# HGRN's 16 chunk score products issued between the k-steps of one cross-attention memory unit in place of in one run

## The chip, the cores and the metric

The kernel runs on the 8 cores of one Trainium2 chip, two dies of four cores (0 to 3, 4 to 7). Every core runs the same program on its own 128 of the 1024 tokens, and none waits for another. The time is the device time in microseconds (us) of the slowest core. Each core has a matrix engine (TensorE, PE in the profile, with its weight loads as PEld), a vector engine (DVE), a scalar engine (ACT), a GpSimd engine (POOL) and a queue that issues transfers (SP). Each engine works through its own list of instructions in the order written, and the lists meet at semaphores.

## The reference, cut to what matters

One decoder layer: a combined projection, four token mixers side by side (FoX attention, Mamba-2, GLA, HGRN2), their output projection, a cross-attention over 256 memory tokens, and a gated MLP with a short convolution. The change touches two pieces: the intra-chunk scores of HGRN2 (chunks of 16 tokens, 4 heads) and the key half of the memory projection.

```python
def chunked_gated_linear_attention(q, k, v, log_decay, chunk):      # HGRN: chunk = 16
    ...
    att = jnp.where(causal, jnp.einsum('bnihd,bnjhd->bnhij', q_dec, k_inv), 0.0)
    o = jnp.einsum('bnhij,bnjhv->bnihv', att, v)
    ...
    o = o + jnp.einsum('bnihd,bnhdv->bnihv', q_dec, s_in)

def memory_cross_attention(h, mem_n, w_q, w_kv, w_o, q_norm, k_norm):
    ...
    k, v = jnp.split(mem_n @ w_kv, 2, axis=-1)                      # mem_n: 256 x 1024, w_kv: 1024 x 2048
    k = rms_norm(k.reshape(b, m, XA_HEADS, XA_HEAD_DIM), k_norm)
```

## The kernel before, in words

The order on every engine is written out by hand. The large projections are done with numbers split in two: `split_matmuls` (L1772 to L1774) makes three products of a high and a low part for each k-step of 128 rows. GpSimd makes the two parts of each weight tile (`split`, L1459 and L1461 in the profile) in two slots that take turns, so that the split of unit u+2 waits until the TensorE has done with unit u.

**The memory units.** The memory projection is cut into 16 units of 1024 x 128 columns. Unit u below 8 makes the keys: 8 k-steps of three products with 256 columns into PSUM bank u % 2, which ACT then copies out (L758). These units depend on little, and serve as filling between the small, dependent products of the four mixers. Where they stand is set by the table `FILL`: before a mixer stage of a name, `kv(name)` issues as many of the next units as the table says, and the same calls stand in ACT's list for the copies. The mixers' own order is the list of calls at the end of `pe_mixers` (L699 on).

**The stages around the change.** After unit 1 come FoX's scores for its first two batches of keys, `scores(0, 0)` and `scores(0, 1)` (L592, 12 products that the profile shows as 24, since a float32 product is two matmuls there). Then `h_att` (L623 to L630): 16 HGRN score products, one for each of 8 chunks and 2 pairs of heads, with 128 x 128 weights and 32 columns (L629, 32 in the profile), all into bank 2. It waits for the decayed queries (DVE, `att_ready`) and keys (ACT, `h_kn`), and its last product raises `att`. Then `scores(0, 2)`, which waits until DVE has taken the first batch out (`biased`, L961), unit 2, and `h_out` (L634, L635, L646), which reads the masked scores and waits for them (`att_m`). DVE masks them at L1031, after both batches of `biased` and ahead of the third (L966) and of the key maximum (L976 to L978). After `h_out` stand unit 3, the sum of squares of the HGRN output `y_ms(0)` (L696), the turned maxima (L599), unit 4 and GLA's scores (L653).

Of the kernel before, what the change touches and what calls it, by code (L numbers as in the profile page):

```python
# [27 lines left out]
KT = D // P  # L28
# [20 lines left out]
NG, NH = OWN // CH_GLA, OWN // CH_HGRN  # L49
# [3 lines left out]

FILL = {"keys": 1, "states": 1, "h_att": 0, "h_out": 1, "h_ms": 1, "g_att": 1, "g_out": 1, "g_ms": 1, "s_att": 1, "s_out": 1, "s_ms": 1,
        "fox_rows": 1, "fox_v": 1, "fox_ms": 1, "q_norm": 1, "probs": 2, "probs2": 0}
BATCHES = ((0, 3), (3, 6), (6, 8))

KV_LATE = sum(FILL[stage] for stage in ("q_norm", "probs", "probs2"))  # L60

# [84 lines left out]
def build_program(nc):  # L146
# [7 lines left out]
    with ExitStack() as ctx:  # L154
# [3 lines left out]
        def E(name):  # L158
            if name not in sems:
                sems[name] = ctx.enter_context(nc.semaphore(name))  # L160
            return sems[name]
# [66 lines left out]
        HKN, HQX, HATT = take("h_keys", [P, 2, NH, P]), take("h_qx", [P, 2, NH, 2, CH_HGRN]), take("h_att", [P, 4, P])  # L228
# [35 lines left out]
        PS = [PSUM[:, 512 * i:512 * i + 512] for i in range(8)]  # L264
# [26 lines left out]
        def w_split(w):  # L291

            return (E("w_lo"), (3, 4, 5)[w]) if w < 3 else (E("w_split"), w - 2)
# [107 lines left out]
        def pe_rest(pe, split_matmuls):  # L401
# [8 lines left out]
            for g in range(3):  # L410
# [5 lines left out]
                for j in range(2):  # L416
# [14 lines left out]
                    if g == 0 and j == 1:  # L431

                        pe.wait_ge(E("k_sq"), 2)
                        pe.wait_ge(E("k_ln"), 4)
                        pe.matmul(PS[7][:, 0:2 * NO], B64, S[:, 2, 0:2 * NO], start=True, stop=True).then_inc(E("ms"), 1)
            pe_mixers(pe, split_matmuls)

        def late_pool(pool, split):
# [20 lines left out]
        def pe_mixers(pe, split_matmuls):  # L459
            n_kv = [0]  # L460

            def kv(stage):

                for u in range(n_kv[0], min(n_kv[0] + FILL[stage], N_KV)):
                    n_kv[0] += 1
                    s = u % 2
                    pe.wait_ge(*w_split(W_KV + u))
                    if u == 0:
                        pe.wait_ge(E("m_lo"), KT)
                    if u < KT:  # L470
                        if u == 1:
                            pe.wait_ge(E("m_rs"), 1)
                        if u >= 2:

                            pe.wait_ge(E("kv_out"), u if u == KT - 1 else u - 1)
                        if u == KT - 1:

                            pe.wait_ge(E("m_rs"), 2)
                            for m in range(2):
                                mm = pe.transpose(PS[0][:, P * m:P * m + P], RM[:, P * m:P * m + P], IDN)  # L480
                            mm.then_inc(E("rm_tr"), 1)
                        for k in range(KT):
                            w = slice(P * k, P * k + P)
                            mm = split_matmuls(PS[s][:, 0:N_MEM], WH[:, s, w], WL[:, s, w], MTH[:, k, :], MTL[:, k, :], k == 0, k == KT - 1)
                    else:

                        v, q = divmod(u - KT, KT // 2)
                        if q == 0:
                            pe.wait_ge(E("kv_out"), KT + v)
                            pe.wait_ge(E("rm_t"), 1)  # L490
                        for k in range(2 * q, 2 * q + 2):
                            c = slice(512 * (k % 2), 512 * (k % 2) + 512)
                            for m in range(2):
                                w = slice(P * m, P * m + P)
                                mm = split_matmuls(PS[m], MTH[:, k, w], MTL[:, k, w], WH[:, s, c], WL[:, s, c], k == 0, k == KT - 1)
                    mm.then_inc(E("kv_mm"), 1)
# [17 lines left out]
            for h in range(4):  # L514
                mm = pe.matmul(PS[2 + h // 2][:, NO * (h % 2):NO * (h % 2) + NO], CON[0:64, C_SEL.start + P * h:C_SEL.start + P * h + P],
                               GROW[:], start=True, stop=True)
# [4 lines left out]
            for i, (s, t0, t1) in enumerate(TGROUPS):  # L521
                pe.wait_ge(*((E("rows_out"), i + 1) if i < 4 else (E("t_act"), i - 3)))
                if i == 4:
                    kv("keys")
                if s == "gk":
                    pe.wait_ge(E("ga_kend"), 1)
                for t in range(t0, t1):
                    mm = pe.transpose(PS[4 + i % 4][:, P * (t - t0):P * (t - t0) + P], tsource[s][:, P * t:P * t + P], IDN)
                mm.then_inc(E("t_tr"), 1)

            pe.wait_ge(E("t_dve"), 1)
            for j in range(2):
                mm = pe.transpose(PS[4][:, P * j:P * j + P], own_x(j, 1, 1 + OWN), IDN)
# [5 lines left out]
            for t in range(NPT):  # L539
                r = rows(t)  # L540
                for h in range(4):
                    pe.matmul(PS[2][32 * h:32 * h + 32, 0:64], KTOK[0:r, 2, t, 32 * h:32 * h + 32], VT[0:r, 1, t, 64 * h:64 * h + 64],
                              start=t == 0, stop=t == NPT - 1)
            for f in range(2):
                for t in range(NPT):
                    r = rows(t)
                    for hh in range(2):
                        o, v = slice(64 * hh, 64 * hh + 64), P * f + 64 * hh
                        mm = pe.matmul(PS[2][o, 64 + 64 * f:128 + 64 * f], KTOK[0:r, f, t, o], VT[0:r, 2, t, v:v + 64],
                                       start=t == 0, stop=t == NPT - 1)  # L550
# [3 lines left out]
            for t in range(NPT):  # L554
                r = rows(t)
                for g in range(2):
                    o = slice(64 * g, 64 * g + 64)
                    mm = pe.matmul(PS[3][o, 0:P], BTOK[0:r, t, o], XTOK[0:r, t, P * g:P * g + P], start=t == 0, stop=t == NPT - 1)
# [5 lines left out]
            for g in range(2):  # L564
                o = slice(64 * g, 64 * g + 64)
                pe.matmul(PS[5][o, 0:P], KROW[0:1, 3 * P + 64 * g:3 * P + 64 * g + 64], KROW[0:1, 4 * P + P * g:4 * P + P * g + P],
                          start=True, stop=True)
            for h in range(4):
                pe.matmul(PS[4][32 * h:32 * h + 32, 0:64], KROW[0:1, 2 * P + 32 * h:2 * P + 32 * h + 32], VROW[0:1, 64 * h:64 * h + 64],
                          start=True, stop=True)  # L570
            for f in range(2):
                for hh in range(2):
                    at = P * f + 64 * hh
                    mm = pe.matmul(PS[4][64 * hh:64 * hh + 64, 64 + 64 * f:128 + 64 * f], KROW[0:1, at:at + 64],
                                   VROW[0:1, 256 + at:256 + at + 64], start=True, stop=True)
            mm.then_inc(E("states"), 1)

            def scores(p, b):

                i, (t0, t1) = 3 * p + b, BATCHES[b]  # L580
                if i == 0:
                    pe.wait_ge(E("q_norm"), 1)
                    pe.wait_ge(E("k_norm"), 2)
                    pe.wait_ge(E("s2"), 6)
                elif i == 4:
                    pe.wait_ge(E("normed"), 2)
                elif i >= 2:
                    pe.wait_ge(E("biased"), i - 1)
                for t in range(t0, t1):
                    for hh in range(2):  # L590
                        r, at = slice(64 * hh, 64 * hh + 64), NO * (t - t0)
                        mm = pe.matmul(score_bank(i, hh)[:, at:at + NO], K[r, p, P * t:P * t + P], ow(f"fq{p}")[r, :], start=True, stop=True)  # L592
                mm.then_inc(E("scored"), 1)
# [26 lines left out]
                if p == 1:  # L620
                    mm.then_inc(E("y_mm"), 1)

            def h_att():  # L623
                pe.wait_ge(E("att_ready"), 1)
                pe.wait_ge(E("h_kn"), 2 * NH)
                for f in range(2):
                    for n in range(NH):
                        at = 32 * (NH * f + n)
                        mm = pe.matmul(PS[2][:, at:at + 32], HKN[:, f, n, :], HQX[:, f, n, :, :], start=True, stop=True)  # L629
                mm.then_inc(E("att"), 1)  # L630

            def read_out(bank, at, s2, sb, q):

# [59 lines left out]
            def y_ms(j):  # L693
# [3 lines left out]
                  .then_inc(E("y_ms"), 1)  # L697

            kv("states")  # L699
            scores(0, 0)  # L700
            scores(0, 1)
            kv("h_att")
            h_att()
            scores(0, 2)
            kv("h_out")
            h_out()
# [38 lines left out]
        def act_mixers(act, link):  # L745
            n_kv = [0]

            def kv(stage):

                for u in range(n_kv[0], min(n_kv[0] + FILL[stage], N_KV)):  # L750
                    n_kv[0] += 1
# [1227 lines left out]
```

## Time and profile before

| | |
|---|---|
| runs (3), slowest core | 503.09, 545.73, 503.96 us; median 503.96 us |
| the profiled execution | 503.09 us |
| its span on the slowest core (core 3) | 501.3 us, so 1.8 us lie around it |
| its spans on the 8 cores | 481.8 to 501.3 us |

The profile's rows are of core 3 unless they name another core. Start times are us from the span's start. "PEclk" is the clock that TensorE was granted, as a share of 2.4 GHz: 1.00 is 2.4 GHz and 0.50 is 1.2 GHz. A matmul's own duration holds its way through the array; the distance between starts is what it costs in a run.

### The profile page before, as it was taken

Reading aid. Unit: us, or ns where it says so; the run is one execution under the profiler, and the core shown is the slowest. Engines: PE = TensorE matmul, PEld = TensorE weight load, DVE = VectorE, ACT = ScalarE, POOL = GpSimd, SP = SyncE. Lnnn points to the kernel's source line nnn. Section 1 sums busy time; section 2 is a strip of 40 time slices with the busy share of each in tenths; the row PEclk is TensorE's granted clock in tenths of the full one; section 3 lists DMA queues with packets and bytes.
Section 4 is the critical chain, followed back from the end, with each engine's and each line's share of the span. In section 5 each row is a group of like instructions: output and inputs, shape, how many; then the busy total and the mean of one; then the engine's idle time right before and its main releaser. Section 6 shows DMA issues by size and latency. Waiting matters only on the chain.

```text
span 501.3 us, 8330 instructions; the slowest of 8 cores (481.8 to 501.3 us)
## 1 busy us (share of the span) xinstructions
PE 480.9 (96%) x3442; PEld 431.1 (86%) x3442; DVE 283.6 (57%) x532; ACT 161.4 (32%) x298; POOL 122.6 (24%) x90
## 2 busy tenths in 40 slices
PE   4999999999999999999998999998999999989996
PEld 2666788889899999988986899968999999989885
DVE  3783899982444005597466444562245555587773
ACT  5741534322054025460131333332131111102662
POOL 0045043300523222432866211610200000091000
PEclk9999999999999999997999999998888888877888
DMA  7795011108921121411323158831999888886931
GB/s 204 235 312 191 1 42 44 42 1 247 266 75 43 43 68 47 139 45 43 119 93 126 43 151 272 269 108 39 290 339 328 269 239 253 238 252 184 315 112 42
DMA packets 22165, 77.32 MB, mean 154 GB/s; under 512 B 2606, under 2 KB 3248, under 8 KB 22128
## 3 DMA queue, kind: packets, MB, share of 16 engines
q1 hardware_dynamic: 21952, 76.79, 49.6%
q8 instruction: 27, 0.44, 0.4%
q14 instruction: 10, 0.08, 0.0%
q10 hardware_dynamic: 144, 0.00, 0.0%
q0 software_dynamic: 32, 0.00, 0.0%
HBM read 76.26 MB, written 0.52 MB: 153 GB/s over the span
## 4 chain that ended last, share of the span: by engine, by line
PE 88%; DVE 6%; DMA 2%; issue 1%; ACT 1%; SPq 1%; DVEq 0%; ACTq 0%
PE psum L1172 17%; PE psum L1772 15%; PE psum L1774 15%; PE psum L1773 15%; PE psum L1083 8%; PE psum L1855 4%; DMA ring<-xT 2%; PE psum L618 1%; PE psum L1158 1%; PE psum L1140 1%; PE psum L1097 1%; PE psum L406 1%; PE psum L592 1%; DVE g_qx L950 1%; PE psum L1792 1%
## 5 line engine op out<-in xcount | busy, mean ns | idle before, releaser
L1459 POOL TENSOR_SCALAR w_hi<-ring 128x1024 fp32r<-128x1024 f32 x28 | 31.3, 1117 | 195.8 <-PE psum L1774 119.5
L1461 POOL TENSOR_TENSOR w_lo<-ring,w_hi 128x1024 fp32r<-128x1024 f32 x28 | 70.3, 2512 | 2.3
L1772 PE MATMUL psum<-x_hi,w_hi 128*128 128x512 f32 x128 | 52.7, 411 | 8.1 <-DVE w_lo L1603 7.4
L1172 PE MATMUL psum<-gained,more_ring 128*128 128x128 f32 (+1 forms) x384 | 53.7, 313 | 2.0 <-DVEq L1343 2.0
L1172 PEld LDWEIGHTS psum<-gained,more_ring 128*128 128x128 f32 x384 | 53.0, 228 | 2.2 <-DVEq L1343 2.2
L1772 PE MATMUL psum<-w_hi,x_hi 128*128 128x256 f32 x192 | 54.2, 282 | 0.0
L1773 PE MATMUL psum<-w_lo,x_hi 128*128 128x256 f32 x192 | 53.6, 279 | 0.0
L1774 PE MATMUL psum<-w_hi,x_lo 128*128 128x256 f32 x192 | 53.6, 279 | 0.0
L1774 PE MATMUL psum<-x_hi,w_lo 128*128 128x512 f32 x128 | 51.1, 399 | 0.0
L1773 PE MATMUL psum<-x_lo,w_hi 128*128 128x512 f32 x128 | 51.1, 399 | 0.0
L1172 PE MATMUL psum<-gained,ring 128*128 128x130 f32 (+1 forms) x320 | 43.4, 308 | 0.0
L1172 PEld LDWEIGHTS psum<-gained,ring 128*128 128x128 f32 x320 | 43.0, 223 | 0.0
L1772 PEld LDWEIGHTS psum<-x_hi,w_hi 128*128 128x128 f32 x128 | 24.4, 190 | 18.0 <-DVE w_lo L1603 7.4
L1772 PEld LDWEIGHTS psum<-w_hi,x_hi 128*128 128x128 f32 x192 | 36.1, 188 | 0.3 <-issue 0.2
L1773 PEld LDWEIGHTS psum<-w_lo,x_hi 128*128 128x128 f32 x192 | 36.1, 188 | 0.3 <-issue 0.2
L1774 PEld LDWEIGHTS psum<-w_hi,x_lo 128*128 128x128 f32 x192 | 36.1, 188 | 0.0
L1774 PEld LDWEIGHTS psum<-x_hi,w_lo 128*128 128x128 f32 x128 | 24.3, 190 | 5.9
L1773 PEld LDWEIGHTS psum<-x_lo,w_hi 128*128 128x128 f32 x128 | 24.4, 191 | 5.6 <-issue 0.2
L386 DVE SCALAR_TENSOR_TENSOR mem_lo<-ring,params,mem_hi 128x256 fp32r<-128x256 f32 x8 | 5.8, 797 | 30.6 <-ACT mem_hi L313 30.6
L1374 POOL TENSOR_SCALAR down_hi<-ring 128x1024 fp32r<-128x1024 f32 x4 | 4.3, 1074 | 75.6 <-DMA ring<-wall 75.6
L1261 ACT ACTIVATE conv<-gate,params 128x128 f32<-128x128 f32 x22 | 10.9, 494 | 36.4 <-DVE gate L1340 36.4
L1855 PE MATMUL psum<-x_gain,ring 128*128 128x130 f32 (+1 forms) x192 | 21.8, 275 | 0.0
(356 smaller groups left out, 960.5 us busy)
## 6 DMA issues: line engine op xcount, KB each, us to landing
ring<-wall SPq DMA_DIRECT2D x96, 512.0 KB, 5.5
more_ring<-wall SPq DMA_DIRECT2D x36, 512.0 KB, 6.2
ring<-xT SPq DMA_DIRECT2D x7, 512.0 KB, 6.7
ring<-wall SPq DMA_DIRECT2D x2, 384.0 KB, 8.6
const<-consts SPq DMA_DIRECT2D x1, 646.5 KB, 11.1
x_own<-xown SPq DMA_DIRECT2D x1, 532.0 KB, 9.3
ring<-xT SPq DMA_DIRECT2D x2, 256.0 KB, 4.5
out<-out_sb SPq DMA_DIRECT2D x2, 256.0 KB, 2.4
```

The source lines that it names most:

```text
L386: dve.scalar_tensor_tensor(MTL[:, k, :], quad(slot(R_MEM + j))[:, c, :], par(P_MEM, k), MTH[:, k, :].bitcast(F32), ALU.mult, ALU.subtract)\
L406: mm = pe.matmul(PS[4 + j], B64, KSQ[:, j // 2, 512 * (j % 2):512 * (j % 2) + 512], start=True, stop=True)
L592: mm = pe.matmul(score_bank(i, hh)[:, at:at + NO], K[r, p, P * t:P * t + P], ow(f"fq{p}")[r, :], start=True, stop=True)
L1083: mm = pe.matmul(tail_bank(n)[:, 0:NO], weights(ring + n)[:, k, :], rhs(k), start=i == 0, stop=i == KT - 1)
L1172: mm = pe.matmul(tail_bank(i)[:, 0:NO - c0], weights(R_UP + i)[:, k, :], HX[:, k, c0:NO], start=k == 0, stop=k == KT - 1)
L1261: act.activation(FY[:, f % 2, 0:OWN], FG[:, f % 2, 2:NO], ACT.Identity, scale=PAR[:, P_FW.start + 3 * f + 2:P_FW.start + 3 * f + 3], bias= ...
L1459: pool.tensor_scalar(hi, slot(ring), 1.0, 1.0, ALU.mult, ALU.mult).then_inc(E("w_rounded"), 1)
L1461: pool.tensor_tensor(lo, slot(ring), hi.bitcast(F32), ALU.subtract).then_inc(E("w_split"), 1)
L1772: pe.matmul(out, hi_w, hi_x, start=first, stop=False, **form)
L1773: pe.matmul(out, hi_w, lo_x, start=False, stop=False, **form)
L1774: return pe.matmul(out, lo_w, hi_x, start=False, stop=last, **form)
L1855: mm = pe.matmul(own_bank(m)[:, 0:n], weights(R_OWN + m)[:, k, :], XO[:, k, lead:NX], start=k == 0, stop=k == KT - 1)
```

## The change

`kv` takes a function `between` and calls it after each of the first seven k-steps of a key unit. `h_att` becomes such a function: after k-steps 0 to 4 it issues three products each, after k-step 5 the sixteenth, after k-step 6 none. The waits for `att_ready` and `h_kn` now stand after k-step 0, and `att` is raised by the sixteenth product, two k-steps ahead of the unit's end. The table moves unit 2 from the place ahead of `h_out` to that of `h_att`, on TensorE and, by the same table, on ACT. No product is added or removed, and no transfer, bank or buffer changes.

```diff
-FILL = {"keys": 1, "states": 1, "h_att": 0, "h_out": 1, "h_ms": 1, "g_att": 1, "g_out": 1, "g_ms": 1, "s_att": 1, "s_out": 1, "s_ms": 1,
+FILL = {"keys": 1, "states": 1, "h_att": 1, "h_out": 0, "h_ms": 1, "g_att": 1, "g_out": 1, "g_ms": 1, "s_att": 1, "s_out": 1, "s_ms": 1,
...
-            def kv(stage):
+            def kv(stage, between=None):
...
                             mm = split_matmuls(PS[s][:, 0:N_MEM], WH[:, s, w], WL[:, s, w], MTH[:, k, :], MTL[:, k, :], k == 0, k == KT - 1)
+                            if between and k < KT - 1:
+                                between(k)
...
-            def h_att():
-                pe.wait_ge(E("att_ready"), 1)
-                pe.wait_ge(E("h_kn"), 2 * NH)
-                for f in range(2):
-                    for n in range(NH):
-                        at = 32 * (NH * f + n)
-                        mm = pe.matmul(PS[2][:, at:at + 32], HKN[:, f, n, :], HQX[:, f, n, :, :], start=True, stop=True)
-                mm.then_inc(E("att"), 1)
+            def h_att(k):
+
+                if k == 0:
+                    pe.wait_ge(E("att_ready"), 1)
+                    pe.wait_ge(E("h_kn"), 2 * NH)
+                for i in range(3 * k, min(3 * k + 3, 2 * NH)):
+                    f, n = divmod(i, NH)
+                    mm = pe.matmul(PS[2][:, 32 * i:32 * i + 32], HKN[:, f, n, :], HQX[:, f, n, :, :], start=True, stop=True)
+                    if i == 2 * NH - 1:
+                        mm.then_inc(E("att"), 1)
...
-            kv("h_att")
-            h_att()
+            kv("h_att", h_att)
```

On TensorE the list from the end of FoX's first scores (L592) up to the start of unit 2 and its first k-step reads, before:

```order
1107 L592 MATMUL psum<-own,fox_k 128x130 [waits s2,k_norm,q_norm]
1108 L592 MATMUL psum<-own,fox_k 128x130 x11
1109 L629 MATMUL psum<-h_qx_63,h_keys_62 128x32 [waits h_kn,att_ready]
1110 L629 MATMUL psum<-h_qx_63,h_keys_62 128x32 x15
1111 L592 MATMUL psum<-own,fox_k 128x130 [waits biased]
1112 L592 MATMUL psum<-own,fox_k 128x130 x3
1113 L1772 MATMUL psum<-mem_hi_49,w_hi 128x256 [waits kv_out,w_split]
```

The same place in the changed kernel, where L594 is the FoX score, L632 the HGRN score, and L1775 to L1777 the three products of a k-step:

```order
1107 L594 MATMUL psum<-own,fox_k 128x130 [waits s2,k_norm,q_norm]
1108 L594 MATMUL psum<-own,fox_k 128x130 x11
1109 L1775 MATMUL psum<-mem_hi_49,w_hi 128x256 [waits kv_out,w_split]
1110 L1776 MATMUL psum<-mem_lo_50,w_hi 128x256
1111 L1777 MATMUL psum<-mem_hi_49,w_lo 128x256
1112 L632 MATMUL psum<-h_qx_63,h_keys_62 128x32 [waits h_kn,att_ready]
1113 L632 MATMUL psum<-h_qx_63,h_keys_62 128x32 x2
1114 L1775 MATMUL psum<-mem_hi_49,w_hi 128x256
```

The run of 16 is gone, and unit 2 has moved ahead of the third batch of FoX scores. The unit's end in the changed kernel, from its sixth k-step to `h_out` (L638):

```order
1130 L1775 MATMUL psum<-mem_hi_49,w_hi 128x256
1131 L1776 MATMUL psum<-mem_lo_50,w_hi 128x256
1132 L1777 MATMUL psum<-mem_hi_49,w_lo 128x256
1133 L632 MATMUL psum<-h_qx_63,h_keys_62 128x32
1134 L1775 MATMUL psum<-mem_hi_49,w_hi 128x256
...
1140 L594 MATMUL psum<-own,fox_k 128x130 [waits biased]
1141 L594 MATMUL psum<-own,fox_k 128x130 x3
1142 L638 MATMUL psum<-own,h_s2_77 64x1 [waits h_qe,att_m]
```

Between the sixteenth HGRN product and `h_out` stand two k-steps and four FoX scores; before it was four FoX scores and the whole unit.

## Rows read from the trace of the kernel before

**Rows 1.** Spans and mean granted clock of the cores
```profile
core 1: 499.7 us, clock 0.932
core 2: 501.3 us, clock 0.932
core 3: 501.3 us, clock 0.932
```

**Rows 2.** Chain that ended last, from the page, shares of the span
```profile
PE 88%; DVE 6%; DMA 2%; issue 1%; ACT 1%; SPq 1%; DVEq 0%; ACTq 0%
```

**Rows 3.** Timeline of TensorE, core 3: start, us, instructions, idle before
```profile
223.34 1.61 PE L592 MATMUL psum<-own,fox_k 64*128 64x130 f32 x24
224.88 3.76 PE L629 MATMUL psum<-h_qx,h_keys 128*128 128x32 f32 x32
229.76 1.24 PE L592 MATMUL psum<-own,fox_k 64*128 64x130 f32 x8 [1.13 <-DVE probs_t L961]
...
231.52 0.41 PE L1774 MATMUL psum<-mem_hi,w_lo 128*128 128x256 f32 x1
...
235.36 0.39 PE L1774 MATMUL psum<-mem_hi,w_lo 128*128 128x256 f32 x1
...
235.83 0.28 PE L1774 MATMUL psum<-mem_hi,w_lo 128*128 128x256 f32 x1
236.04 0.29 PE L634 MATMUL psum<-own,h_s 64*64 64x1 f32 x4
...
237.76 0.38 PE L1772 MATMUL psum<-mem_hi,w_hi 128*128 128x256 f32 x1
237.98 0.28 PE L1773 MATMUL psum<-mem_lo,w_hi 128*128 128x256 f32 x1
238.10 0.28 PE L1774 MATMUL psum<-mem_hi,w_lo 128*128 128x256 f32 x1
...
240.58 0.28 PE L1774 MATMUL psum<-mem_hi,w_lo 128*128 128x256 f32 x1
...
241.13 0.60 PE L599 MATMUL psum<-const,key_max 128*65 128x128 f32 x4
...
245.08 0.47 PE L1772 MATMUL psum<-mem_hi,w_hi 128*128 128x256 f32 x1
245.39 0.28 PE L1773 MATMUL psum<-mem_lo,w_hi 128*128 128x256 f32 x1
```

**Rows 4.** Windows, core 3: busy us by engine (instructions), PEclk, DMA share, GB/s
```profile
228.40:228.80 0.40, 0.23 (x3) 0.12 (x2) 0.37 (x3) 0.00 (x0) 0.00 (x0) 0.95 0.51 82
228.80:235.50 6.70, 5.74 (x29) 5.51 (x30) 6.34 (x15) 0.00 (x0) 0.00 (x0) 0.50 0.21 73
268.60:270.70 2.10, 0.07 (x1) 0.00 (x0) 1.51 (x3) 0.42 (x1) 1.79 (x2) 1.00 0.77 250
```

**Rows 5.** Windows of other cores, same columns: core 2, then core 6
```profile
228.80:235.50 6.70, 6.08 (x48) 5.37 (x48) 5.99 (x15) 0.38 (x1) 0.72 (x1) 0.75 0.12 42
225.00:229.00 4.00, 4.00 (x39) 3.88 (x35) 3.83 (x6) 0.00 (x0) 2.54 (x2) 0.89 0.01 2
```

**Rows 6.** Timeline of TensorE on core 2, the same three places
```profile
224.53 3.76 PE L629 MATMUL psum<-h_qx,h_keys 128*128 128x32 f32 x32
234.54 0.29 PE L634 MATMUL psum<-own,h_s 64*64 64x1 f32 x4
```

**Rows 7.** Timeline of DVE, core 3
```profile
230.57 1.25 DVE L1031 TENSOR_TENSOR h_att<-psum,const 128x128 f32<-128x128 f32 x4
234.91 0.43 DVE L978 TENSOR_TENSOR key_max<-key_max 128x260 f32<-128x260 f32 x1
242.30 0.43 DVE L1016 TENSOR_TENSOR tmp<-psum,tmp 128x260 f32<-128x260 f32 x1 [6.96 <-ACT tmp L836]
```

**Rows 8.** Timeline of POOL, core 3: the split of unit 4
```profile
236.27 1.04 POOL L1459 TENSOR_SCALAR w_hi<-ring 128x1024 fp32r<-128x1024 f32 x1 [9.16 <-PE psum L1774]
237.40 2.39 POOL L1461 TENSOR_TENSOR w_lo<-ring,w_hi 128x1024 fp32r<-128x1024 f32 x1
```

## The prediction

> **What bounds the kernel now.** I read the spans of the cores first [rows 1]: cores 2 and 3 end together at 501.3 us, core 1 at 499.7 us, so a gain counts only as far as all three have it. The chain of work that ended last is 88% TensorE [rows 2]: time taken out of TensorE's list is time taken off the end, unless another engine then comes late. Then the timeline around the change [rows 3]. From the start of the HGRN scores at 224.88 us to the start of `h_out` at 236.04 us pass **11.16 us**. The reader is to see three things in it. The run of 32 matmuls takes (3.76 - 0.28) / 31 = 0.112 us each, 3.59 us in all. Then TensorE is idle for 1.13 us, until DVE has taken FoX's first batch. Then unit 2 is slow: from 231.52 to 235.36 us lie 18 distances of 0.213 us, where unit 3 has 21 distances in 240.58 - 238.10 us, 0.118 us each. The windows say why [rows 4]: from 228.8 to 235.5 us the granted clock is 0.50, so 1.2 GHz, and the fall begins at the very end of the run of HGRN scores (0.95 in the 0.4 us before). Core 2 has the same fall at half the length: mean clock 0.75 over the same stretch [rows 5], and there the stretch takes 234.54 - 224.53 = **10.01 us** [rows 6].
>
> **What the engine did before it fell.** On core 6 TensorE was busy for 4.00 of 4.00 us up to 229 us, and the clock had fallen already (mean 0.89) [rows 5]: not the idle time, but the run of 32-column products stands ahead of the fall. On the other side core 3 kept 1.00 through an idle stretch, 0.07 us busy of 2.10, that lies behind wide products [rows 4]. I take from this that the narrow products do not hold the clock and that wide ones beside them would. The Trainium skill ("TensorE: Matmul & The Clock Gate", Why this matters for your kernels) says otherwise: what keeps the clock is a TensorE without long idle gaps between bursts. By that rule the fall here would have nothing to do with the narrow products, mixing them with wide ones would not remove it, and the change would give only the idle time back; the rows of core 6 speak against it.
>
> **The change part by part.**
> - *The 16 products.* None is removed: 3.59 us, as before. Between wide products each pass still needs its own weights, and I see no reason for more or less.
> - *Unit 2.* 24 matmuls at full clock: 24 x 0.118 = 2.83 us.
> - *FoX's third batch.* 8 matmuls at the full-clock pace of the first two batches, (224.88 - 223.34) / 24 = 0.064 us [rows 3], 0.51 us. Its wait goes: it is now reached near 224.88 + 3.59 + 2.83 = 231.3 us or later, and DVE released it at 229.76 us.
> - *Passing to `h_out`*: 236.04 - 235.83 = 0.21 us, as before.
> - *New passages.* Six times TensorE turns from float32 products back to the unit's. The nearest rows are the starts of units 3 and 5 [rows 3]: the first distance is 0.22 us (237.76 to 237.98) or 0.31 us (245.08 to 245.39) in place of 0.118 us. So a passage costs 0 to 0.19 us; I take 0.10 us, as the first is a passage after small products as here: 0.60 us, bounds 0 and 1.15 us.
> - *The mask.* DVE's mask takes 1.25 us [rows 7] and starts only after the sixteenth product has come through the array (0.28 us, the length of one matmul). Behind that product stand 6 x 0.118 + 0.51 + 0.21 + 0.10 = 1.53 us of TensorE's own work. Both are 1.53 us, so this wait, hidden so far by the whole unit, now lies bare; I add 0.15 us for the semaphore, bounds 0 and 0.4 us. DVE is free for it: it began the mask of before at 230.57 us, and the new sixteenth product ends near 231 us.
>
> The sum is 3.59 + 2.83 + 0.51 + 0.21 + 0.60 + 0.15 = **7.9 us**. Core 3 gains 11.16 - 7.9 = **3.3 us**, core 2, with the shorter fall, 10.01 - 7.9 = **2.1 us**.
>
> **What comes late next.** All behind moves up by the gain. GpSimd's split of unit 4 began when unit 2 ended, after 9.16 us without work [rows 8], so it moves up with it; it takes until 239.79 us, 3.5 us after unit 2's end. In the changed order FoX's batch, `h_out`, unit 3 and the turned maxima stand between unit 2 and unit 4, over 6 us, so it stays hidden. DVE's key maximum ended at 235.34 us and moves to about 236 us, since the mask starts about 0.5 us later; TensorE asks for it at 241.13 us, now at 237.8 us: 1.8 us of cover are left. DVE then had 6.96 us without work before HGRN's finish [rows 7]. ACT's copy of unit 2 moves up with the unit. The transfers are not touched; each follows a split.
>
> **The time.** In the profiled execution core 2 would be the last, at 501.3 - 2.1 = 499.2 us, with 1.8 us around it 501.0 us, against 503.1 us. The median of the runs is 0.9 us above the profiled one, and how long the fall lasts on the slowest core differs between cores and so between executions. I take the middle of 2.1 and 3.3 us: 503.96 - 2.7 = **501.3 us**.
>
> **The rivals.**
> - *The clock holds* (the forecast): 0.68. Its own range: 503.96 less 1.2 (core 2's gain with dear passages and a long mask wait) to 4.0 us (core 3's with neither): 500.0 to 502.8 us.
> - *The clock falls all the same*, within the mixed stretch, as long as before: 0.5 of 6.7 us is lost, 3.35 us. The stretch takes 7.9 + 3.35 = 11.25 us against 11.16 us; the gain is nil and the time 504.0 us. If it falls for half as long, 9.6 us, so a gain of 1.6 us on core 3 and 0.4 us on core 2, 503.0 us. For it speaks that the mixed stretch still has more float32 passes (32) than wide ones (24); against it that no unit in rows 3 at full clock lost it. Together 0.18. The skill's rule above ends here.
> - *Slower*, the other side: the mixed stretch falls as before, and at the half clock each of the six passages costs twice the dear 0.19 us, 2.3 us in place of 0.6. That is 7.9 + 3.35 + 1.7 = 12.95 us, 1.8 us longer: 505.8 us. It decides from the point where passages and mask cost 3.3 us more together with the fall than I take. 0.07.
> - *The gain is lost later*, in the 2.1 us in which TensorE waits for DVE and ACT at 268.6 us, or by a fall of the clock in another place, since everything now meets the clock's changes at another moment. The chain there starts from TensorE's own products, so I hold it small: 503.9 us, 0.07.
>
> All four lie within 2% (10 us) of 503.96 us, about what a measurement of this kernel can tell from no change: within 0.97, faster 0.01, slower 0.02, the rest for what I don't see. The range from 498.8 us (the full 4.0 us and one fall fewer elsewhere, about 1.2 us on the slowest core) to 504.4 us (the fall stays, passages a little dearer than taken) leaves out the slower case and little more.
>
> **What would show it.** In the changed kernel's profile: the granted clock 1.00 from 225 to 236 us on every core; 0.118 us between the wide products of unit 2; no wait of FoX's third batch for DVE; 7.9 us from the first HGRN or unit 2 product to `h_out`; a wait of `h_out` for the mask of under 0.5 us. Wrong would be a clock of 0.50 anywhere in that stretch, first distances after the narrow products well over 0.22 us, or a TensorE wait after 236 us that rows of before don't have.

## The result, and the profile after

The changed kernel takes a median of 501.97 us over 10 runs (501.35 us the fastest), the kernel before 503.78 us beside it. The ratio is **0.9966 [0.9955, 0.9976]**: 1.7 us less, between 1.2 and 2.3 us. A second comparison (run e11 below) gave 0.9942 [0.9923, 0.9962], 2.9 us less. Both are within the 2% that the prediction took for no change that can be told, and both are gains. A few executions (531.20 us here, 545.73 and 548.27 us of the kernel before, 550.07 us of e10 below) had cores of one die at a lower clock throughout, and the ratios leave such executions out.

The spans of the cores in the profiled execution (501.38 us), which answer to [rows 1]:

```profile
core 1: 496.9 us, clock 0.938
core 2: 499.6 us, clock 0.934
core 3: 499.4 us, clock 0.935
```

The chain of work that ended last, from the page, answers to [rows 2]; what bounds the kernel is the same:

```profile
PE 88%; DVE 6%; DMA 3%; ACT 1%; issue 1%; SPq 0%; DVEq 0%; ACTq 0%
```

TensorE's timeline around the change, now of core 2, answers to [rows 3] and [rows 6] (start, us, instruction, count). L1775 to L1777 are unit 2's three products of a k-step, L632 the HGRN scores, L594 FoX's scores and L638 the first product of `h_out`:

```profile
224.20 1.61 PE L594 MATMUL psum<-own,fox_k 64*128 64x130 f32 x24
225.74 0.39 PE L1775 MATMUL psum<-mem_hi,w_hi 128*128 128x256 f32 x1
...
226.08 0.28 PE L1777 MATMUL psum<-mem_hi,w_lo 128*128 128x256 f32 x1
226.20 0.75 PE L632 MATMUL psum<-h_qx,h_keys 128*128 128x32 f32 x6
226.78 0.36 PE L1775 MATMUL psum<-mem_hi,w_hi 128*128 128x256 f32 x1
226.99 0.28 PE L1776 MATMUL psum<-mem_lo,w_hi 128*128 128x256 f32 x1
227.10 0.28 PE L1777 MATMUL psum<-mem_hi,w_lo 128*128 128x256 f32 x1
...
232.14 0.28 PE L1777 MATMUL psum<-mem_hi,w_lo 128*128 128x256 f32 x1
232.35 0.72 PE L594 MATMUL psum<-own,fox_k 64*128 64x130 f32 x8
232.99 0.29 PE L638 MATMUL psum<-own,h_s 64*64 64x1 f32 x4
...
238.44 0.65 PE L601 MATMUL psum<-const,key_max 128*65 128x128 f32 x4 [0.18 <-DVE key_max L981]
```

From the first wide product to `h_out` pass 232.99 - 225.74 = **7.25 us**, with no wait of FoX's third batch and none of `h_out`. The wide products stand 0.12 us apart. One new wait is in view, 0.18 us at the turned maxima.

Two windows of core 2, which answer to [rows 4] and [rows 5] (busy us of PE, PEld, DVE, ACT and POOL with instructions, granted clock, DMA share, GB/s). The first is the changed stretch, at the full clock without idle time; the second is a stretch some 40 us later, where TensorE waits 2.0 us for ACT, as it did before:

```profile
225.00:236.00 11.00, 11.00 (x115) 9.93 (x112) 10.37 (x19) 0.77 (x2) 6.24 (x4) 1.00 0.16 50
265.90:269.40 3.50, 1.45 (x9) 1.19 (x9) 1.52 (x4) 0.98 (x3) 3.14 (x2) 0.99 0.48 152
```

**Where the time went.** The starts of TensorE's rows cut the mixers into five stages. The table gives means over 16 profiles of a core each: two executions of 8 cores of the kernel before (its own and e1), and two of the changed one (its own and e11). Stage E ends at the last product of the last sum of squares. The mean granted clock of two windows stands below.

| | before | changed | gain |
|---|---|---|---|
| A: first FoX score to `h_out` | 12.13 (11.52 to 12.97) | 8.80 (8.79 to 8.80) | 3.33 |
| B: to the first turned maxima | 5.10 | 5.45 | -0.35 |
| C: to the first Mamba score | 18.19 | 18.25 | -0.06 |
| D: to the second turned maxima | 11.92 | 11.96 | -0.04 |
| E: to the last sum of squares | 17.98 (17.68 to 19.25) | 18.44 (17.69 to 19.26) | -0.46 |
| all | 65.32 | 62.89 | 2.43 |
| clock below 1.00 from 224 to 240 us | 16 of 16 | 0 of 16 | |
| clock 0.83 from 264 to 274 us | 3 of 16 | 8 of 16 | |

Stage A gains 3.33 us on average and takes the same time on every core now. A quarter of it is given back further on, in B and in E. Behind the five stages the clock falls as well: near 340 us on 11 of the 16 profiles before and 15 of the 16 changed ones, near 450 us on 13 and 15. The table doesn't hold what that costs.

### The profile page after: what moved, and what is told of

It reads as the page before. It is cut to its first block, busy times and chain, and to the rows that moved or that the text cites. A ratio compares the mean times of both kernels' runs of the same rounds, so it can differ in the third digit from the quotient of the medians.

```text
span 499.6 us, 8330 instructions; the slowest of 8 cores (495.4 to 499.6 us)
## 1 busy us (share of the span) xinstructions
PE 481.6 (96%) x3442; PEld 430.5 (86%) x3442; DVE 283.3 (57%) x532; ACT 161.2 (32%) x298; POOL 121.3 (24%) x90
## 4 chain that ended last, share of the span: by engine, by line
PE 88%; DVE 6%; DMA 3%; ACT 1%; issue 1%; SPq 0%; DVEq 0%; ACTq 0%
PE psum L1175 17%; PE psum L1775 15%; PE psum L1776 15%; PE psum L1777 15%; PE psum L1086 8%; PE psum L1858 4%; DMA ring<-wall 2%; PE psum L620 1%; PE psum L1161 1%; DVE key_max L979 1%; DMA ring<-xT 1%; PE psum L1143 1%; PE psum L594 1%; PE psum L1100 1%; PE psum L406 1%
## 5 line engine op out<-in xcount | busy, mean ns | idle before, releaser
L1775 PE MATMUL psum<-x_hi,w_hi 128*128 128x512 f32 x128 | 53.2, 416 | 7.2 <-DVE w_lo L1606 6.7
L1775 PE MATMUL psum<-w_hi,x_hi 128*128 128x256 f32 x192 | 54.2, 282 | 0.0
L1777 PE MATMUL psum<-w_hi,x_lo 128*128 128x256 f32 x192 | 53.6, 279 | 0.0
L1777 PE MATMUL psum<-x_hi,w_lo 128*128 128x512 f32 x128 | 51.5, 403 | 0.0
L1775 PEld LDWEIGHTS psum<-x_hi,w_hi 128*128 128x128 f32 x128 | 24.5, 192 | 17.6 <-DVE w_lo L1606 6.7
L1775 PEld LDWEIGHTS psum<-w_hi,x_hi 128*128 128x128 f32 x192 | 36.1, 188 | 0.3 <-issue 0.2
L1777 PEld LDWEIGHTS psum<-w_hi,x_lo 128*128 128x128 f32 x192 | 36.1, 188 | 0.0
L1777 PEld LDWEIGHTS psum<-x_hi,w_lo 128*128 128x128 f32 x128 | 24.6, 192 | 6.1
```

The costliest lines, as they stand in the source:

```text
L1775: pe.matmul(out, hi_w, hi_x, start=first, stop=False, **form)
L1777: return pe.matmul(out, lo_w, hi_x, start=False, stop=last, **form)
```

## The experiments

Each ratio is to the kernel before, run on the same chip. Two chips were used: the one of e1, e2, e3 and e7 granted a higher clock over the whole kernel (mean 0.98 to 0.99 in e1, 0.93 to 0.95 in the changed kernel), so its times are near 486 us, while the stretches told of here look alike. "Before" in a diff is the kernel before, "changed" the changed one.

**e1: the kernel before again**, no edit.

> The kernel before once more, for a second profile of its clock. Theory A (the run of 32-column HGRN products loses the clock): on all 8 cores the granted clock falls to 0.50 at the end of the run or just behind it, for 3.4 or 6.8 us, and the stretch from the first FoX score to h_out takes 11.5 or 12.6 us. Rival B (the fall of the first profile was chance): some cores without a fall, at about 9.4 us. It also shows how often the clock falls near 268, 338 and 447 us in the kernel before, which the changed kernel's profile shows on 4, 7 and 7 of 8 cores.

It took 486.54 us, against 486.64 us for the median beside it. The fall of the clock is there on all 8 cores, at one of two lengths. Windows of core 0 (the short fall) and core 1 (the long one):

```profile
224.00:240.00 16.00, 14.88 (x129) 13.49 (x126) 10.63 (x21) 1.25 (x4) 6.57 (x5) 0.89 0.13 44
224.00:240.00 16.00, 15.38 (x126) 14.07 (x124) 10.79 (x21) 0.77 (x2) 6.29 (x4) 0.79 0.10 34
```

With the profile of before that makes 16 of 16, 6 short and 10 long. So the fall belongs to the kernel, and not to one execution or one core.

The two profiles also show the order of events. On 8 of the 16 cores, all with the long fall, the clock fell while TensorE was still in the run of narrow products, ahead of any idle time; on the other 8 it fell 0.1 to 2.2 us behind the start of the idle time. Core 4 of the profile of before, up to the fall and then from it to the run's end, with TensorE busy throughout:

```profile
224.00:229.80 5.80, 5.80 (x63) 5.54 (x61) 5.56 (x9) 0.38 (x1) 3.46 (x2) 1.00 0.00 1
229.90:230.80 0.90, 0.90 (x5) 0.84 (x4) 0.83 (x4) 0.00 (x0) 0.00 (x0) 0.50 1.03 300
```

**e2: the run stays whole, unit 2 stands behind it.** FoX's batch finds its scores taken out, so the idle time is gone, but the 16 products are not mixed. What follows the run is now the wide unit and not FoX's batch, so two things change at once.

```diff
-FILL = {... "h_att": 0, "h_out": 1, ...
+FILL = {... "h_att": 1, "h_out": 0, ...
             scores(0, 1)
-            kv("h_att")
             h_att()
+            kv("h_att")
             scores(0, 2)
```

> The 16 products stay one run, unit 2 follows at once, then FoX's third batch: the idle 1.13 us is gone, the narrow run is not. Theory A: the clock still falls behind the run on all cores, and unit 2 runs at 0.213 us a product for one or two stretches; from the first FoX score to h_out 8.8 + 1.7 to 3.4 = 10.5 to 12.1 us, time 0 to 1 us under the kernel before. Rival C (the idle time made the clock fall): 1.00 on all cores, 8.6 us, time as the changed kernel's, 1.7 us under before.

The ratio is 0.998 [0.9959, 1.0], stage A 10.13 us on average. Neither theory has it whole: three cores (1, 2 and 5) held the clock and took 8.80 us, five lost it, three of them for the short fall. Core 1, then core 3, first by TensorE's timeline and then by windows:

```profile
224.89 3.76 PE L629 MATMUL psum<-h_qx,h_keys 128*128 128x32 f32 x32
...
232.15 0.28 PE L634 MATMUL psum<-own,h_s 64*64 64x1 f32 x4
```
```profile
225.82 4.35 PE L629 MATMUL psum<-h_qx,h_keys 128*128 128x32 f32 x32
...
236.13 0.28 PE L634 MATMUL psum<-own,h_s 64*64 64x1 f32 x4
```
```profile
224.00:236.00 12.00, 12.00 (x124) 10.93 (x121) 11.26 (x19) 0.77 (x2) 6.46 (x4) 1.00 0.13 46
```
```profile
228.90:235.60 6.70, 6.70 (x33) 6.48 (x34) 3.69 (x11) 0.11 (x1) 0.00 (x0) 0.50 0.25 81
```

On core 3 TensorE is busy for 6.70 of 6.70 us at half the clock: idle time isn't needed for the fall. On core 1 the same list holds the clock: the run alone does not always bring the fall. And where the clock holds, the run and unit 2 take what the mixture takes (8.80 us in stage A): mixing saves nothing at the full clock, beyond the wait of FoX's batch that e2 removes too.

**e3: unit 2 first, then the run, then FoX's batch.** The run now stands directly ahead of things that wait for it.

```diff
-FILL = {... "h_att": 0, "h_out": 1, ...
+FILL = {... "h_att": 1, "h_out": 0, ...
```

> Unit 2 first, then the 16 products in one run, then FoX's third batch and h_out: the same move of the unit as in the change, without mixing. The mask is then covered by 0.7 us of work only, so h_out waits about 0.8 us: 9.6 us from the first FoX score to h_out at full clock. Theory A: the clock falls on all cores during or behind the run, now over FoX's batch, h_out and unit 3, so 1.7 to 3.4 us are lost up to the turned maxima; time within 1 us of the kernel before. Rival D (the gain is the move of the unit, not the mixing): clock 1.00, time 1 us under before.

The ratio is 1.0061 [1.0039, 1.0083], 2.9 us slower than before, where a time within 1 us was expected. All 8 cores lose the clock, and now two waits lie bare. Core 3's timeline of TensorE, and the window:

```profile
227.73 4.09 PE L629 MATMUL psum<-h_qx,h_keys 128*128 128x32 f32 x32
...
232.67 1.24 PE L592 MATMUL psum<-own,fox_k 64*128 64x130 f32 x8 [0.85 <-DVE probs_t L961]
...
234.79 0.38 PE L634 MATMUL psum<-own,h_s 64*64 64x1 f32 x4 [0.88 <-DVE h_att L1031]
```
```profile
227.30:237.60 10.30, 8.57 (x69) 6.93 (x68) 9.99 (x19) 0.38 (x1) 3.39 (x2) 0.67 0.28 103
```

Stage A takes 11.55 us and B 7.63 us, since the low clock reaches into unit 3. Where unit 2 stands is thus not what gives the gain; the table's move alone loses.

**e7: the changed kernel with an idle stretch put back.** TensorE waits for the mask ahead of FoX's batch.

```diff
             kv("h_att", h_att)
+            pe.wait_ge(E("att_m"), 1)
             scores(0, 2)
```

> The changed kernel with one wait more: FoX's third batch waits for the mask too, which makes TensorE idle for about 0.8 us right behind the mixed unit. Theory A: clock 1.00 on all cores there, 8.8 + 0.8 = 9.6 us from the first FoX score to h_out, time 0.8 us over the changed kernel, so 0.9 us under before. Rival C (idle time beside the products makes the clock fall): 0.50 on most cores behind the idle time, and a time of 1 us or more over before.

The ratio is 0.9961 [0.9944, 0.9979] on this chip. The idle time is there, 0.57 us, and the clock stayed at 1.00 on 8 of 8 cores. TensorE's timeline and the window, core 1:

```profile
232.25 0.72 PE L594 MATMUL psum<-own,fox_k 64*128 64x130 f32 x8 [0.57 <-DVE h_att L1035]
```
```profile
224.00:236.00 12.00, 11.43 (x119) 10.30 (x116) 10.72 (x19) 0.77 (x2) 6.56 (x4) 1.00 0.15 46
```

It is half as long as the 1.13 us of before, so it shows that half as much idle time behind the mixture does no harm, and no more. Stage A costs the 0.6 us that TensorE waits (9.44 us), and B is back at 5.10 us, so the 0.35 us that the changed kernel loses there are gone: TensorE now comes to the turned maxima after the key maximum is done.

**e4 and e8: six products, then four, between k-steps** in place of three.

```diff
-                for i in range(3 * k, min(3 * k + 3, 2 * NH)):
+                for i in range(6 * k, min(6 * k + 6, 2 * NH)):   # e4; e8 has 4
```

> The changed kernel with six products in each of the first two gaps and four in the third, none after: 3 passages in place of 6, and the wide products make up less of the mixed part. If passages cost what I took (0.10 us), 0.3 us less from the first FoX score to h_out than the changed kernel's 8.8 us, so 8.5 us, and no fall of the clock: time 0.3 us under the changed kernel, 2.0 under before. Rival: the order of products at full clock is free (the run of 16 behind FoX's scores took 8.80 us on the cores without a fall), so 8.8 us. Rival: the thinner mixture loses the clock on some cores, 10.5 to 12.2 us there, and most of the gain is gone.

> The changed kernel with four products in each of the first four gaps: between three (8 of 8 cores held the clock) and six (7 of 8). From the first FoX score to h_out 8.8 us on every core that holds, since passages turned out to cost nothing net and h_out does not wait for the mask; no fall on 8 cores if mixing works as I think; the time is the changed kernel's within 0.3 us. Rival: a fall on one or two cores, as with six, and a time 0 to 1 us over it.

e4 gave 0.9963 [0.995, 0.9976], e8 0.9953 [0.9938, 0.9967], neither apart from the changed kernel. With six a gap seven cores took 8.78 to 8.80 us in stage A, and core 4 took 11.90 us: its clock fell to 0.50 with TensorE busy throughout. With four, all eight took 8.78 to 8.80 us. Core 4 of e4, before the fall and in it:

```profile
224.00:227.60 3.60, 3.60 (x37) 3.48 (x34) 3.46 (x5) 0.00 (x0) 2.46 (x2) 1.00 0.03 8
227.80:234.40 6.60, 6.60 (x34) 6.38 (x35) 3.42 (x10) 0.38 (x1) 0.58 (x1) 0.50 0.20 73
```

Fewer passages bought nothing: six in the changed kernel, four in e8 and three in e4 give the same stage A to 0.02 us.

**e5: the split of unit 4 waits for the key maximum.** The changed kernel's DVE has one step that became longer, and GpSimd worked beside it. Core 2 of the changed kernel, timelines of DVE and then of POOL:

```profile
231.67 1.27 DVE L1034 TENSOR_TENSOR h_att<-psum,const 128x128 f32<-128x128 f32 x4
...
234.28 2.90 DVE L979 TENSOR_TENSOR key_max<-probs_t 128x1040 f32<-128x1040 f32 x1
```
```profile
232.58 1.04 POOL L1462 TENSOR_SCALAR w_hi<-ring 128x1024 fp32r<-128x1024 f32 x1 [4.59 <-PE psum L1777]
233.71 2.38 POOL L1464 TENSOR_TENSOR w_lo<-ring,w_hi 128x1024 fp32r<-128x1024 f32 x1
```

The first step of the maximum takes 2.90 us, on all 16 cores of the two profiles; before the change it took 1.24 us on all 16, here on core 3:

```profile
232.90 1.24 DVE L976 TENSOR_TENSOR key_max<-probs_t 128x1040 f32<-128x1040 f32 x1
```

The subtraction that makes the low part ends at 236.09 us, and the step ends 1.1 us behind that, about what it takes when it is alone: as if it had stood still. The edit keeps the two apart:

```diff
+                if u == 4:
+                    pool.wait_ge(E("key_max"), 1)
                 split(W_KV + u, ring_of_kv(u), u % 2)
```

> The changed kernel, but GpSimd's split of unit 4 waits until DVE has the key maximum. Theory E (the first step of the key maximum, 2.90 us in the changed kernel's profile and 1.24 us before, is held up by the split's subtraction that now runs beside it): it takes 1.24 us again on all cores, and the turned maxima start 0.35 us earlier behind h_out (5.10 us in place of 5.45). The split then starts near 236 us and unit 4 waits for it about 1.4 us, so the time is about 1 us over the changed kernel's, 0.7 under before. Rival F (the 2.90 us come from something else, such as the matrix products or copies beside it): 2.90 us stays, with the same wait of unit 4.

Core 2 of e5, DVE and then POOL:

```profile
234.11 1.24 DVE L981 TENSOR_TENSOR key_max<-probs_t 128x1040 f32<-128x1040 f32 x1
```
```profile
236.64 1.05 POOL L1464 TENSOR_SCALAR w_hi<-ring 128x1024 fp32r<-128x1024 f32 x1 [8.81 <-DVE key_max L983]
```

The step is back at 1.24 us and B at 5.10 us on all 8 cores, so the split beside it is the cause. But unit 4 then waits 1.6 us for its weights, stage C grows from 18.25 to 20.11 us, and the ratio, 0.9966 [0.995, 0.9982], shows no profit.

The Trainium skill ("SBUF — State Buffer", Who interferes with whom) says that a DVE instruction with two inputs in SBUF contends with a GpSimd instruction that reads SBUF, and calls the pair of ports that they share an exclusive lock. The 2.90 against 1.24 us agree with that.

**e6 and e9: two ways to fill the wait near 266 us.** e6 has two units ahead of Mamba's `s_ms` and none ahead of `fox_rows`; e9 takes the first half of Mamba's `finish`, cut in two for it, ahead of the second key maximum on DVE, and a unit ahead of the turned maxima on TensorE.

```diff
-FILL = {... "s_ms": 1,
-        "fox_rows": 1, ...
+FILL = {... "s_ms": 2,
+        "fox_rows": 0, ...
```

> The changed kernel with unit 10 moved by the table from behind the turned maxima to ahead of the sum of squares of the Mamba output, where TensorE idles for 2.0 us and the clock falls on half the cores. Theory G (the fall near 266 us comes of that idle time, and gives back 1.55 us on a core that has it): no core falls there; TensorE then waits about 1 us for the row maxima. From the turned maxima's predecessor on: 0.9 us less for the idle time that is filled, up to 1.55 us less on cores that fell, so 1 to 2 us under the changed kernel, 3 to 4 us under before. Rival: the split of unit 10 is not ready and the idle time only changes its name, 0 to 1 us under the changed kernel.

```diff
-            max_turned(1)
             kv("fox_rows")
+            max_turned(1)
...
-            key_max(1)
             finish(2)
+            key_max(1)
+            finish(2, 1)
```

> The changed kernel with DVE's second key maximum moved behind the first part of the Mamba finish, and unit 10 ahead of the second turned maxima. In the changed kernel the three steps of that maximum are held up by two splits (1.84, 1.42 and 2.51 us in place of 1.24, 0.70 and 0.43) and TensorE idles 2.0 us behind them. Expected: the sum of squares of the Mamba output follows its unit at once, unit 10 covers the maximum, TensorE waits about 1 us for the row maxima, no fall of the clock near 266 us: the end comes 2.5 to 4 us before the changed kernel's, 4 to 5.5 us under before (ratio 0.989 to 0.992). Rival: the maximum ends no earlier than before (near 269 us) and stays the bound, so 1 us or less under the changed kernel.

Both missed: 1.0021 [1.001, 1.0033] and 1.003 [1.002, 1.0041]. The wait moved and grew. In e6 TensorE waits 4.3 us for the row maxima, in e9 3.4 us there and 1.1 us for the second key maximum, and the clock falls in that wait or behind it on all 8 cores of both. TensorE's waits in e6, then in e9 (waiting line <- what ended it: us in all, times, longest; the 1.3 us also hold the 0.2 us at the first key maximum):

```profile
PE psum L607 <- DVE softmax L985: 4.3, 1, 4.3
```
```profile
PE psum L607 <- DVE softmax L985: 3.4, 1, 3.4
PE psum L601 <- DVE key_max L981: 1.3, 2, 1.1
```

What held DVE was again a split: in e6 two steps of `finish` (L1011) take 3.01 us beside a subtraction on POOL; in the changed kernel the two take 0.74 us. Core 2 of e6, DVE and POOL:

```profile
271.00 3.01 DVE L1011 SCALAR_TENSOR_TENSOR own<-tmp,params 128x130 f32<-128x130 f32 x2 [2.82 <-ACT tmp L839]
```
```profile
267.99 2.43 POOL L1464 TENSOR_TENSOR w_lo<-ring,w_hi 128x1024 fp32r<-128x1024 f32 x1
...
271.52 2.34 POOL L1464 TENSOR_TENSOR w_lo<-ring,w_hi 128x1024 fp32r<-128x1024 f32 x1
```

**e10: the split of unit 10 waits for DVE's last step ahead of that sum of squares.** If splits make the wait near 266 us long, taking one out from beside the second key maximum should shorten it.

```diff
+                if u == 10:
+                    pool.wait_ge(E("y_pre"), 1)
                 split(W_KV + u, ring_of_kv(u), u % 2)
```

> The changed kernel, but GpSimd's split of unit 10 waits until DVE has finished the first part of the Mamba output. Theory E (DVE's steps with both operands in SBUF stand still while the split's subtraction runs): the second key maximum's steps 2 and 3 take 0.70 and 0.43 us in place of 1.42 and 2.51, the sum of squares of the Mamba output follows its unit without the 2.0 us of idle time, and unit 10 then waits for its split until about 268.4 us, where it started at 269.1 us: 0.7 us earlier from there on, and less idle time in one piece, so fewer cores with a fall near 266 us. Time 0.5 to 1.5 us under the changed kernel, ratio to before 0.9935 to 0.9955. Rival (e6 and e9 again): the later split collides with DVE's next step, the wait only moves to the row maxima, and the time is the changed kernel's or more.

**e11: the changed kernel again**, beside e8 and e10 on their chip, no edit.

> The changed kernel once more, on the same chip as the two beside it, for the comparison with them and for a second profile: no fall between 220 and 240 us on any core, 8.8 us from the first FoX score to h_out, a fall near 266 us on about half the cores, time 1.7 us under before (ratio 0.996 to 0.997).

e10 takes 499.64 us, 0.9905 [0.9884, 0.9927] of before; the changed kernel there 501.09 us, 0.9942 [0.9923, 0.9962]. The intervals overlap by 0.0004 only, and five of e10's six runs (499.18 to 500.15 us) lie below the fastest of e11's six (500.70 us): e10 beats the changed kernel too, and by more than was expected (a ratio of 0.9935 to 0.9955). DVE and POOL of core 2 in the changed kernel:

```profile
261.58 1.42 DVE L980 TENSOR_TENSOR key_max<-key_max 128x520 f32<-128x520 f32 x1
263.03 2.51 DVE L981 TENSOR_TENSOR key_max<-key_max 128x260 f32<-128x260 f32 x1
...
266.47 1.03 DVE L1007 SCALAR_TENSOR_TENSOR tmp<-own,tmp 128x260 f32<-128x260 f32 x1
```
```profile
262.53 2.71 POOL L1464 TENSOR_TENSOR w_lo<-ring,w_hi 128x1024 fp32r<-128x1024 f32 x1
```

and the same in e10:

```profile
261.58 0.70 DVE L982 TENSOR_TENSOR key_max<-key_max 128x520 f32<-128x520 f32 x1
262.31 0.43 DVE L983 TENSOR_TENSOR key_max<-key_max 128x260 f32<-128x260 f32 x1
...
264.08 0.43 DVE L1009 SCALAR_TENSOR_TENSOR tmp<-own,tmp 128x260 f32<-128x260 f32 x1
```
```profile
264.59 1.05 POOL L1464 TENSOR_SCALAR w_hi<-ring 128x1024 fp32r<-128x1024 f32 x1 [4.15 <-DVE tmp L1009]
```

The last of these DVE steps ends at 264.51 us in place of 267.50 us. Stage D falls from 11.96 to 9.60 us; E rises from 18.44 to 19.20 us, since unit 10 now waits 1.2 us for its weights. On the cores of the changed kernel without the second fall E takes 17.69 us; against those, e10 gains 2.36 us in D and loses 1.51 us in E. The remaining 0.75 us or so of its mean gain are the falls that no longer come. Together the five stages take 61.30 us against 62.89 us, on all cores alike (61.27 to 61.31 us), and the clock holds from 264 to 274 us on 8 of 8. The kernel before has the same long steps in its second key maximum (1.42 and 2.50 us on core 2); e10's edit was not tried there, so it isn't shown whether it needs the change. The same window of core 2 in the changed kernel and in e10, busy us of PE, PEld, DVE, ACT and POOL, clock, DMA share and GB/s:

```profile
264.00:274.00 10.00, 7.95 (x33) 6.18 (x32) 4.73 (x9) 1.32 (x3) 4.99 (x4) 0.83 0.35 106
```
```profile
264.00:274.00 10.00, 8.75 (x71) 7.41 (x71) 4.72 (x7) 1.97 (x4) 9.16 (x6) 1.00 0.26 88
```

## Why the prediction was right, and where it was not

**The clock: right.** The forecast was 1.00 on every core; it came on 16 of 16, against falls on 16 of 16 before. The rival in which the clock falls all the same is gone, at either length, and with it the slower case, which needed the fall and dear passages both. The reason that was given, that the narrow products bring the fall and not the idle time, holds for half of what the runs show. The fall began ahead of the idle time on 8 of 16 cores of before, and with no idle time in the stretch on 5 of 8 cores of e2, so idle time isn't needed. But with run and idle time together the fall came on 16 of 16 before the change and on 8 of 8 in e3, and without the idle time on 5 of 8. The idle time may have a part in that. It isn't shown, because in e2 the wide unit also stands directly behind the run. Mixing removes the fall even with half of that idle time left (e7); beside mixed products at its old length it wasn't tried.

**The rule of the Trainium skill** ("TensorE: Matmul & The Clock Gate", Why this matters for your kernels), which has the clock lost to long idle gaps between bursts, would have e2, in which stage A has no idle time left, hold the clock as well as the mixing. e2 gave 2.0 us in stage A and the mixing 3.3 us, and e2's falls came with a busy TensorE. Idle gaps are not the sole cause here. Near 266 us, though, falls do go with idle time: none of 8 cores in e10 without the wait, 8 of the changed kernel's 16 and 3 of the 16 before with a wait of 2.0 us, 16 of 16 in e6 and e9 with 4.3 and 3.4 us.

**The terms of the stretch.** 7.9 us were forecast and 7.25 us came. The passages were right: the distance behind the narrow products is 226.99 - 226.78 = 0.21 us in place of 0.118 us, so 0.09 us against the 0.10 us taken. FoX's batch with the passage to `h_out` took 0.64 us (232.35 to 232.99), where 0.51 + 0.21 us were forecast, and its wait is gone. Two terms were too dear:

- *The 16 products, 3.59 us.* The step said that each pass costs 0.112 us between wide products as well. A group of six passes takes 226.78 - 226.20 = 0.58 us, 0.097 us each: the group's first weight load starts at 226.08 us, with the last wide product, and is covered by it. Five groups and the rest make 5 x 0.58 + 0.14 = 3.04 us (231.33 to 231.47 for the last two). That is 0.55 us less than the sum had.
- *The mask, 0.15 us.* It cost nothing. DVE began it at 231.67 us and ended at 232.94 us, `h_out` began at 232.99 us; both sides were equal, as worked out, and no time came on top: in e8 and e4 the sixteenth product comes two and three gaps earlier, and on cores that hold the clock stage A takes the same 8.79 us.

The sum did not have two further turns, into unit 2 at its start and out of it to FoX's batch; they cost 0.10 and 0.09 us more than the distance within a unit. With them the terms add up again: 3.04 + 2.83 + 6 x 0.09 + 0.64 + 0.19 = 7.24 us. The products gained what their passages cost (3.04 + 0.54 = 3.58 us, the 3.59 us of the unbroken run), so the forecast's 0.60 us for passages came on top of a cost that was already counted.

So core 2 gained 10.01 - 7.25 = 2.8 us in the stretch, where 2.1 us were forecast, and core 3's kind of fall 3.9 us.

**"All behind moves up by the gain": the step that failed.** Two things that the prediction had in hand behaved otherwise.

- *The key maximum's cover of 1.8 us* was counted with the durations of before. The subtraction of unit 4's split did move up, as said, but onto DVE's step, which went from 1.24 to 2.90 us (e5 shows the cause). The cover was used up and 0.18 us of a wait appeared on core 2; on average stage B lost 0.35 us. The prediction had asked whether the split itself would be late, not what it does to the engine beside it. A TensorE wait behind 236 us was one of its own signs of being wrong, and it came.
- *The second stretch, near 266 us.* "A fall of the clock in another place" was given little. It was there: 3 of 16 before, 8 of 16 after, at 19.24 - 17.69 = 1.55 us each. In the profiles of before all three were among the 6 cores with the short fall at 228 us, none among the 10 with the long one; e2, e3 and e4 fit this: of all 21 cores with a fall of 6.8 us or more in the first stretch none had the second, of the 42 without a fall in the first (changed kernel, e2, e4, e7 and e8) 26 had it. That removing the first fall brings the second is a pattern over cores; why it does isn't shown. It takes 0.46 us of the mean, and more of the slowest core, as it needs only one of eight.

Together these two outweigh what the stretch gained beyond the forecast. On the slowest core of the tables the five stages went from 66.04 to 63.72 us, 2.3 us; the runs gave 1.7 and 2.9 us; forecast were 2.7 us. That the total came near is in part luck, with an error on either side: without the two later losses the mean gain would have been 2.43 + 0.35 + 0.46 = 3.2 us.

**The slower case** needed a wait or a passage that costs 3.3 us more together with a fall. e3 shows the nearest to it, 2.9 us slower, but by the order and not by the passages.

## What to carry to other kernels

A few microseconds of narrow products can cost TensorE its clock for as long again or twice as long (3.4 or 6.8 us for a run of 3.6 us); look at the granted clock behind each such run, and put the products between wide, independent ones, a few at a time. Before you count on a step's cover behind the change, ask which GpSimd work with SBUF inputs will now lie beside it: a DVE step can take twice its time or more. And a wait further on can be worth nearly as much as the change itself (1.7 and 2.9 us): one semaphore that held a split back by some 3 us gave another 1.5 us here, where filling the same wait with more work ended above the kernel before.

## What the runs showed of the hardware that was not expected

- The clock falls with TensorE 100% busy ahead of the fall and in it (e4: 3.60 of 3.60 us, then 6.60 of 6.60 us at 0.50). The same list can hold it on one core and lose it on the next (e2 held it on three of eight), while with three products a gap it held on all 56 cores of seven profiles (changed, e11, e5, e6, e7, e9, e10), and with four on all 8.
- DVE steps with two inputs in SBUF beside a GpSimd subtraction: 2.90 us for 1.24, 2.51 us for 0.43, and 1.03 us for 0.43 beside the high part of a split. Those that read PSUM kept theirs: FoX's L969 and L971 took 1.13 and 1.12 us with a split beside them at 258.5 us, and 1.13 us at 232.94 us in e5 without one.
- A narrow product behind a wide one is a little cheaper, 0.097 us a pass, than in a run of its own kind, 0.112 us.
